# A two-layer attention trunk: the first layer's head pairs taken two steps at a time on TensorE

**Profile.** The page is one execution under the profiler, slowest core; times in us unless marked ns, Lnnn a source line. Parts: engine busy times, 40 slices in busy tenths (PEclk is TensorE's granted clock), DMA queues, the critical chain, the costliest instruction groups (busy, mean ns, idle before and its releaser), DMA issues.

```text
span 1455.4 us, 25922 instructions
## 1 busy us (share of the span) xinstructions
PE 1408.7 (97%) x10252; PEld 1325.7 (91%) x10252; DVE 857.6 (59%) x1392; ACT 681.0 (47%) x1289; POOL 524.6 (36%) x292
## 2 busy tenths in 40 slices
PE   6899999999999999999999999989999999999997
PEld 6778888799999999999987888868999999999997
DVE  7655555423575567456765766663257556755666
ACT  5544444433352336223745777774324423542355
POOL 2512122054443353335551122113534334434444
PEclk9999999999999999999999999989999999999999
DMA  6224233122221232123221222211223222222313
GB/s 264 76 87 137 98 125 106 46 87 80 102 92 62 86 116 88 59 84 118 73 73 68 75 96 90 75 46 55 80 83 99 76 87 103 86 73 77 111 51 102
DMA packets 50462, 130.69 MB, mean 90 GB/s; under 512 B 5532, under 2 KB 13724, under 8 KB 50240
## 3 DMA queue, kind: packets, MB, share of 16 engines
q1 hardware_dynamic: 45712, 121.23, 25.1%
q10 hardware_dynamic: 4656, 8.21, 1.5%
HBM read 118.85 MB, written 10.57 MB: 89 GB/s over the span
## 4 chain that ended last, share of the span: by engine, by line
PE 88%; DVE 5%; ACT 4%; issue 1%; DVEq 0%; DMA 0%; POOL 0%; ACTq 0%; SPq 0%; POOLq 0%
PE acc L700 61%; PE score L993 9%; PE out_ps L993 4%; PE turned L805 3%; PE out_ps L834 2%; PE turned L993 2%; PE score L767 2%; PE score L782 1%; ACT w_hi L1028 1%; PE score L794 1%; PE out_ps L845 1%; DVE work_c L1411 1%; DVE work_b L1441 1%; PE score L755 0%; DVE x L1645 0%
## 5 line engine op out<-in xcount | busy, mean ns | idle before, releaser
L574 POOL TENSOR_TENSOR w_lo<-w_raw,w_hi 128x1024 fp32r<-128x1024 f32 x142 | 344.6, 2427 | 652.1 <-ACT w_hi L1028 633.8
L700 PE MATMUL acc<-xg_hi,w_hi 128*128 128x288 f32 x2048 | 450.9, 302 | 0.8 <-POOL w_lo L574 0.8
L700 PE MATMUL acc<-xg_hi,w_lo 128*128 128x288 f32 x2048 | 438.6, 296 | 0.0
L700 PE MATMUL acc<-xg_lo,w_hi 128*128 128x288 f32 x2048 | 437.9, 295 | 0.0
L700 PEld LDWEIGHTS acc<-xg_hi,w_hi 128*128 128x128 f32 x2048 | 327.9, 189 | 16.4 <-issue 13.5
L700 PEld LDWEIGHTS acc<-xg_hi,w_lo 128*128 128x128 f32 x2048 | 329.5, 188 | 0.0
L700 PEld LDWEIGHTS acc<-xg_lo,w_hi 128*128 128x128 f32 x2048 | 329.2, 188 | 0.0
L1028 ACT ACTIVATE w_hi<-w_raw 128x1024 fp32r<-128x1024 f32 x146 | 154.5, 1058 | 363.4 <-PE acc L700 360.8
L1556 DVE TENSOR_TENSOR work_b<-work_b,rstd 128x576 f32<-128x576 f32 x44 | 94.4, 2145 | 39.5 <-ACT work_b L1230 39.5
L993 PE MATMUL score<-f_hi,d_hi 128*128 128x288 f32 x352 | 104.8, 298 | 2.6 <-DVE x L1612 2.1
L1127 ACT ACTIVATE pt<-turned 128x256 f32<-128x256 f32 (+3 forms) x128 | 53.8, 420 | 108.4 <-PE turned L805 107.1
(11 more groups left out here) (185 smaller groups left out, 2379.9 us busy)
## 6 DMA issues: line engine op xcount, KB each, us to landing
w_raw<-in_w_gu SPq DMA_DIRECT2D x88, 512.0 KB, 3.4
w_raw<-in_w_in SPq DMA_DIRECT2D x40, 512.0 KB, 3.5
w_raw<-in_w_out SPq DMA_DIRECT2D x16, 512.0 KB, 3.5
d_raw<-in_w_dn SPq DMA_DIRECT2D x16, 512.0 KB, 3.7
d_raw<-in_w_dn SPq DMA_DIRECT2D x32, 256.0 KB, 2.8
out_k_o<-kb ACTq DMA_DIRECT2D x12, 288.0 KB, 2.2
out_v_o<-vf_z ACTq DMA_DIRECT2D x12, 288.0 KB, 2.5
kb<-in_ck SPq DMA_DIRECT2D x12, 256.0 KB, 2.6
```

The costliest lines, as they stand in the source:

```text
L574: pool.tensor_tensor(w_lo[par][:, 0:cols], raw(s, par, cols), w_hi[par][:, 0:cols].bitcast(F32), ALU.subtract).then_inc(wlo_made, 1)
L700: mm = pe.matmul(acc[:, tpar, h, 0:c1 - c0], w[par][:, k * P:(k + 1) * P], a[:, c0:c1], start=first and n == 0, stop=last and n == 2)
```

**Starting point.**

| | before |
|---|---|
| time, median of 3 | 1457.14 us |
| the profiled execution: its time, its span | 1457.25 us, 1455.4 us |
| TensorE matmul busy | 1408.7 us (97%) |
| VectorE, ScalarE, GpSimd busy | 857.6, 681.0, 524.6 us |
| mean granted TensorE clock | 0.993 |
| all waits of TensorE from 104 to 264 us, in the first layer's pairs | 1.3 us |

**Computes.**

```python
def fox_block(q, k, v, cq, ck, qpos, kpos):
    s = jnp.einsum('bqhd,bkhd->bhqk', q, k) * SCALE
    s = s + jnp.transpose(cq, (0, 2, 1))[..., :, None] - jnp.transpose(ck, (0, 2, 1))[..., None, :]
    mask = kpos[None, :] <= qpos[:, None]
    p = jax.nn.softmax(jnp.where(mask, s, -jnp.inf), axis=-1)
    return jnp.einsum('bhqk,bkhd->bqhd', p.astype(v.dtype), v)
...
proj = hn @ w_in              # q, k, v of 12 heads of 64, the gates, the memory queries
...
x = x + o @ w_out
gate, up = jnp.split(rmsnorm(x, g_ffn) @ w_gate_up, 2, axis=-1)
return x + (jax.nn.silu(gate) * up) @ w_down
```

**Patch.** In the first layer's pair calls, apart from the last pair, the products beside the steps are gathered into steps 0, 2, 4, 6 and 8. After the group of an even step TensorE transposes the step before the last, gives out both heads' scores (of the next block, the sample or the next call), and transposes the last step. The lists of the other engines are the same, but which step a slab begins and ends in is worked out from `spread`: the third slab's rounding on ScalarE goes from step 3 to step 4, and the k output on VectorE from step 5 to step 6. The scores of the next call go from step 7 to step 8. Five calls are changed.

```diff
+            self.double = not mem and layer == 0 and not last
             self.late = (2, 2, 1, 3) if last else (3, 4, 2, 5)
...
             return Call(layer, half, par, False, [(t + c, "qkv"[c]) for c in range(3)],
-                        (2, 2, 2, 3, 3, 3, 3, 3, 3) if layer else (2, 3, 3, 3, 2, 3, 2, 3, 3), fill)
+                        (2, 2, 2, 3, 3, 3, 3, 3, 3) if layer else (2, 0, 6, 0, 5, 0, 5, 0, 6), fill)
...
-                if u:
+                if u and c.double:
+                    if u % 2 == 0:
+                        turn(c, u - 2)
+                elif u:
                     turn(c, u - 1)
                 if u == 6:
                     scores_sample(c)
                 elif u > 6 and nxt is not None and nxt.stick:
                     scores_one(nxt, u - 7)
-                elif u == 7 and nxt is not None:
+                elif u == (8 if c.double else 7) and nxt is not None:
                     scores(nxt, 0)
                 elif c.stick and u < 6:
                     scores_one(c, u + 2)
                 elif not c.stick and u in (0, 2, 4):
                     scores(c, u // 2 + 1)
+                if u and u % 2 == 0 and c.double:
+                    turn(c, u - 1)
```

**Effect.** The edit cost 2.0% of the run time.

The changed kernel takes 1485.95 us, the median of five runs (1483.81 to 1486.98), against 1457.16 us before in the same five rounds: a ratio of 1.0197, 95% interval 1.0186 to 1.0208. It is 28.8 us slower. The profiled execution of the changed kernel, at 1486.98 us, is the longest of the five; that of the kernel before took 1457.25 us.

What follows compares the result with a forecast made beforehand. TensorE was taken to bound the first layer's pair calls. Waits of 2.0, 1.7 and 0.5 us in each of five calls, less 1.6 us for merged groups, added 19.4 us: 1476.5 us, range 1467 to 1484.

Steps and rivals of the forecast that it cites:

- TensorE bounds these calls, so new waits go straight into the time.: First layer's pair calls: TensorE waits only 1.3 us in 160 us, so what its stream gains or newly waits for is time.
- The third slab comes 2.0 us late in each call.: Third slab's rounding follows step 3's late copy: some 4.6 us to readiness against 2.46 us of TensorE work; about 2.0 us a call.
- The previous sample's values wait 1.7 us for the previous output's low part.: Values directly behind transposes of steps 0 and 1: low part takes 3.15 us, TensorE covers 1.4 to 1.5; wait about 1.7 us.
- The late copies cost 0.5 us a call at the start of the next call: Sample's exponential now stands behind the late copy of step 6: estimated 0.5 us a call at the next call's start.
- four merged groups of a call give back 0.08 us each, 1.6 us in all.: Four of nine product groups in a call are merged away, each saving about 0.08 us: 1.6 us in five calls.
- The sum, 5 x (2.0 + 1.7 + 0.5) - 1.6 = 19.4 us.: Five calls' three new waits less the merged groups' gain: 19.4 us slower, so 1476.5 us.

**Why the prediction was right on the direction and too low on the size.**

The main cause is two new waits of TensorE in each of the five changed calls, 18.3 us together, and a fall of its clock behind them, 7.4 to 7.9 us. ScalarE and VectorE kept their program order while TensorE handed over its transposes later, so the third slab's rounding and the low part of the previous output became ready too late; the values that need that low part were also wanted 2.3 us sooner in a call, because three of the nine pieces that stood ahead of them had moved behind. With the slab's rounding moved two steps earlier and the sample values put behind the next group of products, all else of the change kept, the kernel took 1457.92 us, ratio to before 1.0011 (1.0002 to 1.0021), where the change alone took 1485.95 us, 1.0197 (1.0186 to 1.0208).

- *TensorE bounds these calls, so new waits go straight into the time.* Right: its two new waits are 18.3 us in the profiled execution, which was 29.7 us longer than the profiled one before, and ahead of and behind the five calls nothing moved by more than 0.3 us.
- *The third slab comes 2.0 us late in each call.* Right: the wait was 1.92 to 1.95 us, and with the sample values moved, so that it was the only one, it added 2.15 us to a call whose clock stayed up. The chain of copy, copy-out, rounding and low part was forecast at 4.6 us from the transpose of step 3 (its three terms, 1.1, 1.05 and 2.36, add up to 4.5) and took 4.66 us.
- *The previous sample's values wait 1.7 us for the previous output's low part.* Right: 1.71 to 1.74 us, and 1.96 us more for a call with the slab's rounding moved earlier, so that it was the only one.
- *The late copies cost 0.5 us a call at the start of the next call; four merged groups of a call give back 0.08 us each, 1.6 us in all.* Their net forecast was 0.2 us a call, and 0.3 us was left when the two waits were removed. That the two are near is partly luck: in that kernel only 0.06 us was added at the start of the next call, 0.3 us stood at the end of the call, ahead of the transposes of step 7, which the prediction did not name, and the merged groups gave back 0.25 us, not 0.32.
- *The sum, 5 x (2.0 + 1.7 + 0.5) - 1.6 = 19.4 us.* This is the step that failed: it took every matmul at the pace of the kernel before, and had no term for the clock. With both waits TensorE's granted clock fell in each call, to 0.56 over 3.9 us in one. With matmuls put into the waits, so that TensorE idled under 0.4 us in each though neither ended earlier, the clock stayed at 1.00 and the time was 1478.03 us, 7.9 us less (7.4 us when each is set against the kernel before of its own session). That kernel lies 21.4 us above the before of its session (1456.61 us), 2.0 us over the forecast sum. So of the 9.4 us by which the change cost more than forecast the clock is 7.4, and it put the time above the range (1467 to 1484 us). The rest is about what the ten waits cost beyond their idle time: 0.24 and 0.23 us each (1.96 against 1.72 us, 2.15 against 1.92), 2.4 us in all.

The Trainium skill's page "TensorE: Matmul & The Clock Gate", section "Part 1: The HAM clock gate (the "warmup" mystery)", says that "the default state is throttled, and activity releases the throttle". The traces agree on the direction: clock 0.56 behind the waits, 1.00 when they are filled with matmuls.

**What to carry to other kernels.**

When one engine's order is regrouped, go through the in-order lists of the others and ask what each stands behind now: here two products, the next weight slab and an output's low part, were queued behind a copy whose input had moved to the end of a longer group. On an engine that had no idle time, price a new wait as the wait plus a possible fall of its clock: here the two waits made a call 4.1 us longer, and the fall behind them 1.55 us more. A reordering can be nearly neutral in itself (ratio 1.0011 once its two waits were removed) and still lose 2% through what it delays.

**What was not expected of the hardware.**

Waits under 2 us on an otherwise fully busy TensorE were enough to bring its granted clock down: in the profiled execution of the changed kernel once in each of the five calls, each of which had two such waits, 11 to 12 us apart. In the first call it was the first wait; busy times in stretches, columns as in the result (length, then busy times, then the granted clock, third from the end):

```profile
115.60:117.35 1.75, 0.04 (x1) 0.00 (x1) 1.23 (x4) 1.05 (x5) 0.00 (x0) 1.00 0.76 287
117.35:118.20 0.85, 0.82 (x7) 0.85 (x8) 0.82 (x3) 0.00 (x0) 0.00 (x0) 1.00 0.00 0
118.20:121.50 3.30, 3.30 (x16) 3.30 (x16) 1.72 (x7) 0.00 (x0) 0.00 (x0) 0.51 0.65 238
```

The fall begins 0.8 us after the wait of 1.74 us has ended, with TensorE busy again, so the cost stands in the trace at matmuls that have nothing to do with the wait. This delay is not fixed: with only the slab wait, in the fourth call, the first pair behind the wait was already slow (0.65 us to the next pair, against 0.36 us behind the same wait in the changed kernel's third call, where the fall came later):

```profile
228.58 0.85 PE L702 MATMUL acc<-xg_hi,w_hi 128*128 128x288 f32 x2 [1.92 <-POOL w_lo L576]
229.23 0.68 PE L702 MATMUL acc<-xg_lo,w_hi 128*128 128x288 f32 x2
```

With only the slab wait the clock fell in two calls of five, with only the values wait in none, in one profiled execution each. What decides whether a single wait brings it down stays open.
